# Starting the gate matrix of a dense expert layer after 45 tiles, with one weight unit behind each group of four tokens

## The chip, the core and the metric

The kernel runs on one core of a Trainium2 chip. The metric is device time in microseconds of one execution. The core has TensorE (matmuls), VectorE, ScalarE and GpSimd, which work at the same time and wait for each other through semaphores, and a queue of DMAs issued by SyncE. In the profile they are PE (PEld for its weight loads), DVE, ACT, POOL and SP.

## The reference, cut to what matters

Two layers of one model are followed by two layers of a second one, over 256 tokens of width 1024. The change lies in the second model's feed-forward part, `peer_ffn`, which runs once in each of its two layers:

```python
q = (t @ w_pq).reshape(T, 8, 2, 128)
s = einsum('thpk,hpnk->thpn', q, sub_keys)          # scores against 2 x 128 keys
top_s, top_i = top_k(s, 16)                         # per half
best_s, best_pos = top_k(top_s[0] + top_s[1], 16)   # 16 experts per head of 128*128
gate = softmax(best_s)
act = gelu(einsum('td,thkd->thk', t, expert_down[experts]))
out = einsum('thk,thkd->td', gate * act, expert_up[experts])
```

There are 16384 experts. The kernel gathers none of them: it computes all 128 x 128 of them for all 256 tokens, and multiplies by a gate that is zero where an expert was not picked.

## The kernel before

`peer` works through 272 weight units of 512 KB for each layer. Units 0 to 15 (`PQ`) give the queries, units 16 to 143 (up to `ND`) are the down projections of 128 expert tiles, and units 144 to 271 the up projections. Tile x is unit 16 + x. A unit passes these steps, over a ring of three buffers (`RING`):

- SP loads it into `raw`, once the slot's last reader, the low-part subtraction of unit i - 3, is done.
- `head(i)` on ScalarE rounds it to `hi`, once TensorE is through with unit i - 3.
- `lo` = raw - hi is computed by GpSimd for i < `BY_POOL` (16 + `FIRST` + 3), and by VectorE in `rest(i)` from there on.
- `down(n)` on TensorE makes 24 matmuls (8 slices by three hi/lo products) into one of four PSUM slots. It waits for lo of unit n.
- `take(n)` on ScalarE, once unit n is done, writes the gelu: into `A[:, x, :]` for x < `FIRST`, into the side buffer `B` for the staged tiles, and into the small buffer `gact` for all later tiles.

The gates are a matrix of 128 tiles by 256 tokens (with experts of a tile on the partitions), and they become known only when VectorE has finished the top-k and ScalarE an Exp. They are made in 64 groups of four tokens (`GROUPS`, `GROUP`):

- `gated(g)` on VectorE builds one-hot rows (`hot1` for three tokens, `hot2` for four); `gated_last(g)` on ScalarE makes the fourth row of `hot1`. There are three buffers of them (`HOTS`).
- `gates(g)` on TensorE makes four fp32 matmuls, recorded as eight, into one of four PSUM slots, `psW(g)`.
- `into_a(g)` on VectorE multiplies the tiles of `A` that already hold a gelu by their gates, for the four tokens. Then `to_a(g)` on ScalarE waits for it (`w_read_dve`) and copies the gates of all other tiles into `A`. A tile whose gelu comes later is multiplied into its gates afterwards.

Each engine's program is written out in a fixed order, so an instruction that waits holds up everything behind it on its engine. TensorE runs the units of 56 tiles, waits for the picks, transposes them (L2078), and goes through 64 groups; a staged unit follows some of them: 11 units (`STAGED`) spread evenly over the 64 groups by `staged_after`. ScalarE's loop for group g is `gated_last(g + 2)`, `to_a(g)`, and, where group g - 1 had a staged unit n, `take(n)` and `head(n + 3)`. VectorE's loop for group g is `gated(g)`, `into_a(g - 2)`, and, where group g - 4 had a staged unit n, `rest(n + 3)`. After the groups, one multiplication over all 11 staged tiles (L2363) and then `weigh(n)` for each later tile. The remaining 61 down units, and the 128 up units, run back to back.

In layer 0 of the two, SP also loads 48 rows of 512 KB for the next layer's modulation between the weight units, from unit `ADA_UNIT` on (`next_mod`), and VectorE reduces them.

Of the kernel before, what the change touches and what calls it, by code (L numbers as in the profile page):

```python
# [20 lines left out]
ALU = mybir.AluOpType  # L21
AX = mybir.AxisListType

P = 128
# [1814 lines left out]
PQ = 16  # L1839
ND = PQ + NE  # L1840
NU = ND + NE
FIRST = 56
STAGED = 11
GROUP = 4
GROUPS = T // GROUP
HOTS = 3
RING = 3
BY_POOL = PQ + FIRST + RING


def staged_after(g):

    n = (g + 1) * STAGED // GROUPS
    return PQ + FIRST + n - 1 if n > g * STAGED // GROUPS else None


ADA_UNIT = PQ + FIRST + STAGED + 8


def next_mod(i):  # L1860

    k = i - ADA_UNIT
    a = k * MODS // 176
    return a if 0 <= a < MODS and (k == 0 or (k - 1) * MODS // 176 < a) else None


NEXT_LOADS = [ND + 84 + 9 * k for k in range(4)]
# [2 lines left out]
def peer(nc, env, l, inp):  # L1870
# [9 lines left out]
    h_hi, h_lo = env["h_hi"], env["h_lo"]  # L1880
    pb = arena(nc, env["X_at"], tag)
    B_at = pb.at[0]
    B = pb("e_b", [P, STAGED, T])
    i1T, i2T, gT = (pb("e_" + n, [P, T]) for n in ("i1T", "i2T", "gT"))
    ngT = pb("e_ngT", [P, GROUPS])
    iota = pb("e_iota", [P, P])
# [44 lines left out]
    with ExitStack() as cx:  # L1931
# [1 line left out]
        ps = cx.enter_context(nc.psum_tensor("e_ps" + str(l), [P, 4, CH], F32))  # L1933
        names = """in_const in_keys diag_ready half_done tile_diag hv_ready h_lo_ready norm_mm lo_pool lo_dve unit_done psd_read score_mm sc_copied
            dve_step t_sub t_exp iv_ready picks_mm picks_copied hot1_ready hot2_ready hot1_act dist_ready neg_ready w_mm w_read_dve w_read_act
            staged_mult weighted g_hi_ready g_lo_ready gate_mm gate_ready prod_done x_done out_x in_crow in_ada ada_done""".split()
        S = {n: cx.enter_context(nc.semaphore("e_" + n + str(l))) for n in names}
        raw_in = [Q["raw0"], Q["raw1"], Q["raw2"]]
        psD = lambda n: psN[:, n % 4, 0:T]
# [13 lines left out]
        with nc.Block() as block:  # L1953

            @block.sync
            def _(sp):
                n1 = COFF["iota"][0]

                def load(i):
                    if i < ND:  # L1960
                        src = inp["down"][l * ND + i, :, :]
                    else:
                        src = inp["up"][l * NE + (i - ND), :, :]
                    lo_wait(sp, i - RING)
                    sp.dma_start(raw[:, i % RING, :], src).then_inc(raw_in[i % RING], 16)

                sp.dma_start(keys[:, :, :].rearrange("p g t -> p (g t)"), inp["keys"][l, :, :]).then_inc(S["in_keys"], 16)
                sp.dma_start(iota[:, :], inp["consts"][:, n1:n1 + P]).then_inc(S["in_const"], 16)
                for i in range(RING, NU):
                    if i == ADA_UNIT:  # L1970
                        sp.wait_ge(S["staged_mult"], 1)
                        if more:
                            sp.dma_start(c_row[:, :], inp["c_row"]).then_inc(S["in_crow"], 16)
                    if i == ADA_UNIT + 4:
                        sp.dma_start(Xr[:, :, :], x_dram).then_inc(G["in_x"], 16)
                    a = next_mod(i) if more else None
# [28 lines left out]
            def _(pe):  # L2005
# [62 lines left out]
                    scores(h - 1)  # L2068
                down(PQ)
                scores(7)  # L2070
                for n in range(PQ + 1, PQ + FIRST):
                    down(n)

                pe.wait_ge(S["sc_copied"], 8)
# [1 line left out]
                for i in range(3):  # L2076
                    for t in range(NT):
                        last = nc.tensor.transpose(ps[:, i, t * P:(t + 1) * P], iv[:, i, t, :], ident[:, :])  # L2078
                    last.then_inc(S["picks_mm"], 1)
                for g in range(GROUPS):  # L2080
                    gates(g)
                    n = staged_after(g)
                    if n is not None:
                        down(n)
                for n in range(PQ + FIRST + STAGED, ND):
                    down(n)

                pe.wait_ge(S["psd_read"], ND)
# [13 lines left out]
            def _(act):  # L2102
# [8 lines left out]
                def take(n):  # L2111
# [3 lines left out]
                    if x < 0:  # L2115
                        h, k = divmod(n, 2)
                        if h >= 2 and k == 0:
                            act.wait_ge(S["score_mm"], h - 1)
                        ins = nc.scalar.activation(qp[:, h % 2, k, :], psD(n), ACT.Copy)
                    elif x < FIRST:  # L2120
                        ins = nc.scalar.activation(A[:, x, :], psD(n), ACT.Gelu)
                    elif x < FIRST + STAGED:
                        if x == FIRST:
                            act.wait_ge(G["x_out"], 16 * (l + 2))
                        ins = nc.scalar.activation(B[:, x - FIRST, :], psD(n), ACT.Gelu)  # L2125
                    else:
                        w = x - FIRST - STAGED
                        if w >= 2:
                            act.wait_ge(S["weighted"], w - 1)
# [17 lines left out]

                def to_a(g):

                    act.wait_ge(S["w_read_dve"], g + 1)  # L2150
                    nc.scalar.activation(A[:, FIRST:NE, g * GROUP:(g + 1) * GROUP], psW(g)[:, FIRST:NE, :], ACT.Copy).then_inc(S["w_read_act"], 1)

                def weighted_head(x):

                    if x >= 2:
                        act.wait_ge(S["unit_done"], ND + x - 1)
                    if x < FIRST:
                        act.wait_ge(S["w_read_dve"], GROUPS)
                    elif x < FIRST + STAGED:
                        act.wait_ge(S["staged_mult"], 1)  # L2160
                    else:
                        act.wait_ge(S["weighted"], x - FIRST - STAGED + 1)
# [19 lines left out]
                for g in range(GROUPS):  # L2182
                    if g + 2 < GROUPS:
                        gated_last(g + 2)
                    to_a(g)
                    n = staged_after(g - 1) if g else None
                    if n is not None:
                        take(n)
                        head(n + RING)
                n = staged_after(GROUPS - 1)  # L2190
                take(n)
                head(n + RING)
                for n in range(PQ + FIRST + STAGED, ND):
                    take(n)
                    head(n + RING)
                    if n == ND - 2:
# [24 lines left out]
            def _(dve):  # L2221
# [67 lines left out]

                def into_a(g):  # L2290

                    dve.wait_ge(S["w_mm"], g + 1)
                    a = A[:, 0:FIRST, g * GROUP:(g + 1) * GROUP]
                    V.tensor_tensor(a, psW(g)[:, 0:FIRST, :], a, ALU.mult).then_inc(S["w_read_dve"], 1)  # L2294

                def rest(i):

# [14 lines left out]
                def weigh(n):  # L2312
                    x = n - PQ
                    dve.wait_ge(S["psd_read"], n + 1)
                    V.tensor_tensor(A[:, x, :], A[:, x, :], gact[:, (x - FIRST - STAGED) % 2, :], ALU.mult).then_inc(S["weighted"], 1)

                def weighted_rest(x):
                    dve.wait_ge(S["g_hi_ready"], x + 1)
# [23 lines left out]
                    V.tensor_copy(dst[:, :], ps[:, i, 0:T]).then_inc(S["picks_copied"], 1)  # L2342
                dve.wait_ge(S["picks_copied"], 3)

                dve.wait_ge(S["psd_read"], PQ + FIRST)
                for g in range(GROUPS):
                    gated(g)
                    if g >= 2:
                        into_a(g - 2)
                    n = staged_after(g - 4) if g >= 4 else None  # L2350
                    if n is not None:
                        rest(n + RING)
                into_a(GROUPS - 2)
                into_a(GROUPS - 1)
                for g in range(GROUPS - 4, GROUPS):
                    n = staged_after(g)
                    if n is not None:
                        rest(n + RING)
                dve.wait_ge(S["w_read_act"], GROUPS)
                first = PQ + FIRST + STAGED  # L2360
                dve.wait_ge(S["psd_read"], first)
                a = A[:, FIRST:FIRST + STAGED, :]
                V.tensor_tensor(a, a, B[:, :, :], ALU.mult).then_inc(S["staged_mult"], 1)  # L2363
                for n in range(first, ND):
                    weigh(n)
                    rest(n + RING)
                    modulation(n + 3)
# [171 lines left out]
```

## Time and profile before

| What | Value |
|---|---|
| median of 3 runs | 3156.9 us (3152.51 to 3158.22) |
| span of the profiled execution | 3155.8 us |
| TensorE matmuls busy | 2957.1 us, 94% |
| VectorE busy | 2309.0 us, 73% |
| ScalarE busy | 1480.3 us, 47% |
| GpSimd busy | 434.3 us, 14% |

The span is the time of the profiled execution as its records show it; it lies 1.1 us below the median of the runs. The two gate stages lie at 1484 to 1621 us and at 2487 to 2624 us. Busy shares over the whole span mix stages with different limits, so the rows below are of those stages. "Idle before" in a row is the time that the engine stood still ahead of the instruction, with what ended it.

### The profile page before, as it was taken

To read this page: it belongs to the slowest core of one execution; us is meant where nothing else is said; L and a number is where in the kernel's file an instruction comes from. 1 tells how busy PE (TensorE), PEld (TensorE's weight loads), DVE (VectorE), ACT (ScalarE), POOL (GpSimd) and SP (SyncE) were. 2 spreads that over 40 slices of the span, in tenths; PEclk is the share of its full clock that TensorE was granted. 3 is DMA by queue.
4 is the path that set the end of the run, shared out by engine and by line. 5 is a ranking of instruction groups with operands and counts; after the bars stand their busy time and mean duration, and the time that the engine had idled before them with its cause. 6 is when DMAs were issued, how large, how long until landed. Compare 5 with 4: busy or idle time off the path is not lost. (4 is left out here: it accounts for less than half of the span.)

```text
span 3155.8 us, 48924 instructions
## 1 busy us (share of the span) xinstructions
PE 2957.1 (94%) x19366; PEld 2700.1 (86%) x19366; DVE 2309.0 (73%) x4101; ACT 1480.3 (47%) x2301; POOL 434.3 (14%) x268
## 2 busy tenths in 40 slices
PE   6899998999999898999899999999899889999999
PEld 6798887878888787999789988888799879988887
DVE  4858996686899776894976677676599496556665
ACT  3354333434433344445654455554444564445554
POOL 0100000010000000697000000001189400000000
PEclk8999998999999999999999999999899999999999
DMA  6435554543455452555146677773255414555665
GB/s 198 161 127 184 204 201 147 199 171 128 173 200 200 154 202 91 166 183 167 46 145 233 221 245 247 273 264 127 101 165 181 131 41 161 184 179 195 192 194 164
DMA packets 125975, 547.96 MB, mean 174 GB/s; under 512 B 13715, under 2 KB 17972, under 8 KB 101300
## 3 DMA queue, kind: packets, MB, share of 16 engines
q1 hardware_dynamic: 125604, 544.30, 51.0%
q8 instruction: 155, 2.54, 0.3%
q14 instruction: 72, 0.59, 0.1%
q10 hardware_dynamic: 144, 0.52, 0.0%
HBM read 538.48 MB, written 6.29 MB: 173 GB/s over the span
## 5 line engine op out<-in xcount | busy, mean ns | idle before, releaser
L2018 PE MATMUL k_psN<-k_hhi,q_hi 128*128 128x256 f32 x2304 | 659.7, 286 | 0.9 <-ACT e_hv L2167 0.4
L2018 PE MATMUL k_psN<-k_hlo,q_hi 128*128 128x256 f32 x2304 | 653.7, 284 | 0.0
L2018 PE MATMUL k_psN<-k_hhi,q_lo 128*128 128x256 f32 x2304 | 653.5, 284 | 0.0
L2300 DVE TENSOR_TENSOR q_lo<-q_raw,q_hi 128x1024 fp32r<-128x1024 f32 x394 | 482.8, 1225 | 184.7 <-ACT q_hi L2109 183.7
L2109 ACT ACTIVATE q_hi<-q_raw 128x1024 fp32r<-128x1024 f32 x538 | 564.4, 1049 | 6.3 <-DMA q_raw<-down 3.7
L741 DVE TENSOR_TENSOR k_wlo<-k_raw,k_whi 128x2048 fp32r<-128x2048 f32 x158 | 361.1, 2289 | 151.0 <-ACT k_whi L568 150.9
L2018 PEld LDWEIGHTS k_psN<-k_hhi,q_hi 128*128 128x128 f32 x2304 | 445.1, 193 | 4.0 <-DVE k_hlo L2326 3.3
L2018 PEld LDWEIGHTS k_psN<-k_hlo,q_hi 128*128 128x128 f32 x2304 | 444.7, 193 | 0.0
L2018 PEld LDWEIGHTS k_psN<-k_hhi,q_lo 128*128 128x128 f32 x2304 | 443.9, 193 | 0.0
L568 ACT ACTIVATE k_whi<-k_raw 128x2048 fp32r<-128x2048 f32 x158 | 301.0, 1911 | 245.2 <-PE f_psA L420 106.7
L1999 POOL TENSOR_TENSOR q_lo<-q_raw,q_hi 128x1024 fp32r<-128x1024 f32 x144 | 370.2, 2582 | 83.6 <-ACT q_hi L2109 83.2
L420 PE MATMUL f_psA<-k_hhi,k_whi 128*128 128x256 f32 x1024 | 297.5, 291 | 24.7 <-DVE k_wlo L741 23.0
L2052 PE MATMUL e_ps<-q_hi,e_ghi 128*128 128x512 f32 x1024 | 315.5, 389 | 2.8 <-DVE e_glo L2319 2.8
L2052 PE MATMUL e_ps<-q_lo,e_ghi 128*128 128x512 f32 x1024 | 315.4, 389 | 0.0
L2052 PE MATMUL e_ps<-q_hi,e_glo 128*128 128x512 f32 x1024 | 315.1, 389 | 0.0
L420 PE MATMUL f_psA<-k_hlo,k_whi 128*128 128x256 f32 x1024 | 293.2, 286 | 0.0
L420 PE MATMUL f_psA<-k_hhi,k_wlo 128*128 128x256 f32 x1024 | 293.0, 286 | 0.0
L2163 ACT ACTIVATE e_ghi<-e_a 128x256 fp32r<-128x256 f32 x256 | 106.9, 418 | 340.4 <-PE e_ps L2052 340.4
L2052 PEld LDWEIGHTS e_ps<-q_hi,e_ghi 128*128 128x128 f32 x1024 | 192.0, 188 | 43.1 <-issue 3.5
L2052 PEld LDWEIGHTS e_ps<-q_lo,e_ghi 128*128 128x128 f32 x1024 | 192.2, 188 | 40.1
L2052 PEld LDWEIGHTS e_ps<-q_hi,e_glo 128*128 128x128 f32 x1024 | 192.2, 188 | 40.0
L420 PEld LDWEIGHTS f_psA<-k_hhi,k_whi 128*128 128x128 f32 x1024 | 200.4, 196 | 28.4 <-issue 25.7
(354 smaller groups left out, 5413.1 us busy)
## 6 DMA issues: line engine op xcount, KB each, us to landing
k_raw<-ws SPq DMA_DIRECT2D x180, 1024.0 KB, 4.8
q_raw<-down SPq DMA_DIRECT2D x288, 512.0 KB, 3.5
q_raw<-up SPq DMA_DIRECT2D x256, 512.0 KB, 4.2
k_x<-ada SPq DMA_DIRECT2D x48, 512.0 KB, 3.5
e_ada<-ada SPq DMA_DIRECT2D x48, 512.0 KB, 5.1
out<-k_x SPq DMA_DIRECT2D x3, 1024.0 KB, 3.9
k_x<-out SPq DMA_DIRECT2D x3, 1024.0 KB, 6.9
k_x<-x SPq DMA_DIRECT2D x2, 1024.0 KB, 5.9
```

What stands on the lines that cost most here:

```text
L420: last = nc.tensor.matmul(psA[:, n % 4, f * T:(f + 1) * T], w[:, c:c + P], x[:, kt, :], start=kt == 0 and i == 0, stop=kt == KT - 1 and i ...
L568: nc.scalar.activation(w_hi[:, g % NW, :], raw[:, g % NRAW, :], ACT.Copy).then_inc(G["hi_ready"], 1)
L741: V.tensor_tensor(w_lo[:, g % NRAW, :], raw[:, g % NRAW, :], w_hi[:, g % NW, :].bitcast(F32), ALU.subtract).then_inc(G["lo_ready"], 1)
L1999: nc.gpsimd.tensor_tensor(lo[:, i % RING, :], raw[:, i % RING, :], hi[:, i % RING, :].bitcast(F32), ALU.subtract).then_inc(S["lo_pool"], 1)
L2018: last = nc.tensor.matmul(psD(n), w, h, start=kt == 0 and i == 0, stop=kt == KT - 1 and i == 2)
L2052: last = nc.tensor.matmul(psY(t, c), g[:, b, tok], w[:, r, c * CH:(c + 1) * CH], start=x == 0 and i == 0, stop=x == NE - 1 and i == 2)
L2109: nc.scalar.activation(hi[:, i % RING, :], raw[:, i % RING, :], ACT.Copy).then_inc(Q["hi_ready"], 1)
L2163: nc.scalar.activation(g_hi[:, x % 2, :], A[:, x, :], ACT.Copy).then_inc(S["g_hi_ready"], 1)
L2300: V.tensor_tensor(lo[:, i % RING, :], raw[:, i % RING, :], hi[:, i % RING, :].bitcast(F32), ALU.subtract).then_inc(S["lo_dve"], 1)
```

## The change

- `FIRST` falls from 56 to 45, so the first gate group comes 11 units earlier. The transposes of the picks move ahead of the last of the 45 units.
- Behind each of the 64 groups stands one down unit (`INSIDE` = 64) in place of 11 units over all groups. 19 down units are left behind the stage in place of 61.
- The gelu of such a unit j (tile 45 + j) is split at token `gates_before(j)` = 4 (j + 2): tokens below go to the side buffer `B` (11 slots, used in turn) and are multiplied by the gates that already lie in `A` (`gate_early`, new, on VectorE); tokens above go straight to `A`, and `into_a` of later groups covers them. So `into_a(g)` covers 45 + g - 1 tiles and `to_a(g)` the rest; before, they covered 56 and 72 always.
- VectorE's loop for group g is `gated(g)`, `into_a(g - 2)`, `gate_early(g - 3)`, `rest(PQ + FIRST + g)`. ScalarE's is `gated_last(g + 2)`, `to_a(g)`, `take(PQ + FIRST + g - 1)`, `head(PQ + FIRST + g + 2)`.
- `BY_POOL` falls from 75 to 64. The single multiplication over the staged tiles goes, and with it 42 of the `weigh` operations.
- The 48 modulation rows start at unit 130 in place of 91, and lie over 138 units in place of 176.

```diff
-FIRST = 56
-STAGED = 11
+FIRST = 45
+SLOTS = 11
+INSIDE = GROUPS
+def gelu_tiles(g):
+    return FIRST + max(0, g - 1)
+def gates_before(j):
+    return min(T, GROUP * (j + 2))
-ADA_UNIT = PQ + FIRST + STAGED + 8
+ADA_UNIT = PQ + FIRST + INSIDE + 5
+ADA_SPAN = PQ + 2 * NE - 4 - ADA_UNIT
...
                     if i == ADA_UNIT:
-                        sp.wait_ge(S["staged_mult"], 1)
+                        sp.wait_ge(S["weighted"], INSIDE)
...
-                for n in range(PQ + 1, PQ + FIRST):
+                for n in range(PQ + 1, PQ + FIRST - 1):
                     down(n)
...
                     last.then_inc(S["picks_mm"], 1)
+                down(PQ + FIRST - 1)
                 for g in range(GROUPS):
                     gates(g)
-                    n = staged_after(g)
-                    if n is not None:
-                        down(n)
-                for n in range(PQ + FIRST + STAGED, ND):
+                    down(PQ + FIRST + g)
+                for n in range(PQ + FIRST + INSIDE, ND):
                     down(n)
...
-                    elif x < FIRST + STAGED:
-                        if x == FIRST:
+                    elif x < FIRST + INSIDE:
+                        j = x - FIRST
+                        ready = gates_before(j)
+                        if j == 0:
                             act.wait_ge(G["x_out"], 16 * (l + 2))
-                        ins = nc.scalar.activation(B[:, x - FIRST, :], psD(n), ACT.Gelu)
+                        if j >= SLOTS:
+                            act.wait_ge(S["weighted"], j - SLOTS + 1)
+                        ins = nc.scalar.activation(B[:, j % SLOTS, 0:ready], psD(n)[:, 0:ready], ACT.Gelu)
+                        if ready < T:
+                            ins = nc.scalar.activation(A[:, x, ready:T], psD(n)[:, ready:T], ACT.Gelu)
...
                 def to_a(g):
+                    x = gelu_tiles(g)
                     act.wait_ge(S["w_read_dve"], g + 1)
-                    nc.scalar.activation(A[:, FIRST:NE, g * GROUP:(g + 1) * GROUP], psW(g)[:, FIRST:NE, :], ACT.Copy).then_inc(S["w_read_act"], 1)
+                    nc.scalar.activation(A[:, x:NE, g * GROUP:(g + 1) * GROUP], psW(g)[:, x:NE, :], ACT.Copy).then_inc(S["w_read_act"], 1)
...
                     to_a(g)
-                    n = staged_after(g - 1) if g else None
-                    if n is not None:
+                    if g:
+                        n = PQ + FIRST + g - 1
                         take(n)
                         head(n + RING)
...
                 def into_a(g):
+                    x = gelu_tiles(g)
                     dve.wait_ge(S["w_mm"], g + 1)
-                    a = A[:, 0:FIRST, g * GROUP:(g + 1) * GROUP]
-                    V.tensor_tensor(a, psW(g)[:, 0:FIRST, :], a, ALU.mult).then_inc(S["w_read_dve"], 1)
+                    dve.wait_ge(S["psd_read"], PQ + x)
+                    a = A[:, 0:x, g * GROUP:(g + 1) * GROUP]
+                    V.tensor_tensor(a, psW(g)[:, 0:x, :], a, ALU.mult).then_inc(S["w_read_dve"], 1)
+                def gate_early(j):
+                    x, ready = FIRST + j, gates_before(j)
+                    dve.wait_ge(S["psd_read"], PQ + x + 1)
+                    a = A[:, x, 0:ready]
+                    V.tensor_tensor(a, a, B[:, j % SLOTS, 0:ready], ALU.mult).then_inc(S["weighted"], 1)
...
-                dve.wait_ge(S["psd_read"], PQ + FIRST)
-                for g in range(GROUPS):
-                    gated(g)
-                    if g >= 2:
+                for g in range(GROUPS + 3):
+                    if g < GROUPS:
+                        gated(g)
+                    if 2 <= g < GROUPS + 2:
                         into_a(g - 2)
-                    n = staged_after(g - 4) if g >= 4 else None
-                    if n is not None:
-                        rest(n + RING)
...
-                a = A[:, FIRST:FIRST + STAGED, :]
-                V.tensor_tensor(a, a, B[:, :, :], ALU.mult).then_inc(S["staged_mult"], 1)
-                for n in range(first, ND):
+                    if g >= 3:
+                        gate_early(g - 3)
+                        rest(PQ + FIRST + g - 3 + RING)
+                for n in range(PQ + FIRST + INSIDE, ND):
                     weigh(n)
```

## Rows read from the trace of the kernel before

**Rows 1.** The page: engines, busy us (share of span) x instructions.
```profile
PE 2957.1 (94%) x19366; PEld 2700.1 (86%) x19366; DVE 2309.0 (73%) x4101; ACT 1480.3 (47%) x2301; POOL 434.3 (14%) x268
```

**Rows 2.** Windows of layer 0: busy of PE, PEld, DVE, ACT, POOL; granted clock; DMA share; GB/s.
```profile
1440.00:1480.00 40.00, 40.00 (x336) 40.00 (x335) 1.10 (x3) 21.63 (x31) 32.34 (x14) 1.00 0.57 185
...
1500.00:1520.00 20.00, 16.16 (x119) 15.28 (x118) 18.95 (x53) 13.84 (x34) 0.00 (x0) 0.91 0.16 52
...
1640.00:1660.00 20.00, 20.00 (x169) 20.00 (x169) 12.36 (x17) 9.43 (x14) 0.00 (x0) 1.00 0.78 288
```

**Rows 3.** Groups by line, 1489 to 1622 us: busy, mean ns | idle before <- releasers.
```profile
L2039 PE MATMUL e_ps<-e_hot,e_hot 128*128 128x128 f32 x512 | 73.5, 300 | 27.6 <-DVE e_hot L2286 13.4 <-ACT e_hot L2146 12.3 <-ACT e_a L2151 1.5
...
L2283 DVE TENSOR_SCALAR e_hot<-e_iota,e_i1T,e_gT 128x128 f32<-128x128 f32 x189 | 53.9, 344 | 0.0
...
L2286 DVE TENSOR_TENSOR e_hot<-e_iota,e_i2T 128x512 f32<-128x512 f32 x63 | 43.4, 689 | 0.0
```

**Rows 4.** Timeline, ScalarE, gelus around both gate stages: start, length, idle before.
```profile
1481.11 0.39 ACT L2121 ACTIVATE e_a<-k_psN 128x256 f32<-128x256 f32 x1 [1.55 <-PE k_psN L2018]
...
1483.99 0.38 ACT L2121 ACTIVATE e_a<-k_psN 128x256 f32<-128x256 f32 x1 [1.55 <-PE k_psN L2018]
...
1620.58 0.38 ACT L2130 ACTIVATE e_gact<-k_psN 128x256 f32<-128x256 f32 x1 [1.55 <-PE k_psN L2018]
...
2487.34 0.38 ACT L2121 ACTIVATE e_a<-k_psN 128x256 f32<-128x256 f32 x1 [1.55 <-PE k_psN L2018]
...
2624.07 0.38 ACT L2130 ACTIVATE e_gact<-k_psN 128x256 f32<-128x256 f32 x1 [1.55 <-PE k_psN L2018]
```

**Rows 5.** Timeline, VectorE, inside the gate stage.
```profile
1514.06 0.39 DVE L2294 TENSOR_TENSOR e_a<-e_ps,e_a 128x224 f32<-128x224 f32 x1 [0.93 <-PE e_ps L2039]
...
1516.15 1.23 DVE L2300 TENSOR_TENSOR q_lo<-q_raw,q_hi 128x1024 fp32r<-128x1024 f32 x1
...
1517.29 0.85 DVE L2283 TENSOR_SCALAR e_hot<-e_iota,e_i1T,e_gT 128x128 f32<-128x128 f32 x3
...
1518.66 0.39 DVE L2294 TENSOR_TENSOR e_a<-e_ps,e_a 128x224 f32<-128x224 f32 x1
```

**Rows 6.** Timeline, ScalarE, at the same place.
```profile
1514.48 0.41 ACT L2151 ACTIVATE e_a<-e_ps 128x288 f32<-128x288 f32 x1 [1.46 <-DVE e_a L2294]
...
1514.79 0.38 ACT L2125 ACTIVATE e_b<-k_psN 128x256 f32<-128x256 f32 x1
...
1515.06 1.06 ACT L2109 ACTIVATE q_hi<-q_raw 128x1024 fp32r<-128x1024 f32 x1
```

**Rows 7.** Timeline, TensorE: three groups' gate matmuls back to back.
```profile
1524.39 2.84 PE L2039 MATMUL e_ps<-e_hot,e_hot 128*128 128x128 f32 x24
```

**Rows 8.** Groups by form: the same kinds of operation at other sizes.
```profile
L1543 ACT ACTIVATE s_tmp<-s_psA 128x128 f32<-128x128 f32 x4 | 0.9, 274 | 6.9 <-PE s_psA L1422 6.9
...
L2135 ACT ACTIVATE e_sc<-e_ps 128x512 f32<-128x512 f32 x16 | 9.6, 598 | 8.2 <-PE e_ps L2027 8.2
...
L2393 DVE TENSOR_TENSOR e_prod<-e_ps,e_gate 128x512 f32<-128x512 f32 x8 | 5.3, 685 | 3.3 <-PE e_ps L2052 3.3
...
L2315 DVE TENSOR_TENSOR e_a<-e_a,e_gact 128x256 f32<-128x256 f32 x122 | 51.8, 425 | 71.6 <-ACT e_gact L2130 71.6
```

**Rows 9.** Timeline of layer 0 where the gate stage starts: TensorE, VectorE, GpSimd.
```profile
1483.80 0.81 PE L2078 MATMUL e_ps<-k_ident,e_iv 128*128 128x128 f32 x6
...
1489.04 5.54 PE L2039 MATMUL e_ps<-e_hot,e_hot 128*128 128x128 f32 x32 [4.43 <-DVE e_hot L2286]
...
1485.34 3.00 DVE L2283 TENSOR_SCALAR e_hot<-e_iota,e_i1T,e_gT 128x128 f32<-128x128 f32 x3
...
1478.25 9.49 POOL L1999 TENSOR_TENSOR q_lo<-q_raw,q_hi 128x1024 fp32r<-128x1024 f32 x4 [1.97 <-ACT q_hi L2109]
```

**Rows 10.** Timeline of layer 1: end of the top-k on VectorE, ScalarE's gelu nearby.
```profile
2442.62 1.27 DVE L2335 TENSOR_TENSOR e_iv<-e_bv 128x256 f32<-128x256 f32 x1
...
2444.14 0.38 ACT L2121 ACTIVATE e_a<-k_psN 128x256 f32<-128x256 f32 x1 [1.55 <-PE k_psN L2018]
```

More of the change, by code:

```diff
@@ L1848 @@
 BY_POOL = PQ + FIRST + RING
-def staged_after(g):
-    n = (g + 1) * STAGED // GROUPS
-    return PQ + FIRST + n - 1 if n > g * STAGED // GROUPS else None
-ADA_UNIT = PQ + FIRST + STAGED + 8
+INSIDE = GROUPS
[5 more added lines that the diff above has]
+ADA_SPAN = PQ + 2 * NE - 4 - ADA_UNIT
 def next_mod(i):
     k = i - ADA_UNIT
-    a = k * MODS // 176
-    return a if 0 <= a < MODS and (k == 0 or (k - 1) * MODS // 176 < a) else None
+    a = k * MODS // ADA_SPAN
+    return a if 0 <= a < MODS and (k == 0 or (k - 1) * MODS // ADA_SPAN < a) else None
 NEXT_LOADS = [ND + 84 + 9 * k for k in range(4)]
@@ L1882, in peer @@
     B_at = pb.at[0]
-    B = pb("e_b", [P, STAGED, T])
+    B = pb("e_b", [P, SLOTS, T])
     i1T, i2T, gT = (pb("e_" + n, [P, T]) for n in ("i1T", "i2T", "gT"))
@@ L1935, in peer @@
             dve_step t_sub t_exp iv_ready picks_mm picks_copied hot1_ready hot2_ready hot1_act dist_ready neg_ready w_mm w_read_dve w_read_act
-            staged_mult weighted g_hi_ready g_lo_ready gate_mm gate_ready prod_done x_done out_x in_crow in_ada ada_done""".split()
+            weighted g_hi_ready g_lo_ready gate_mm gate_ready prod_done x_done out_x in_crow in_ada ada_done""".split()
         S = {n: cx.enter_context(nc.semaphore("e_" + n + str(l))) for n in names}
@@ L2121, in take @@
                         ins = nc.scalar.activation(A[:, x, :], psD(n), ACT.Gelu)
-                    elif x < FIRST + STAGED:
-                        if x == FIRST:
+                    elif x < FIRST + INSIDE:
+                        j = x - FIRST
+                        ready = gates_before(j)
+                        if j == 0:
                             act.wait_ge(G["x_out"], 16 * (l + 2))
-                        ins = nc.scalar.activation(B[:, x - FIRST, :], psD(n), ACT.Gelu)
+                        if j >= SLOTS:
[3 more added lines that the diff above has]
+                            ins = nc.scalar.activation(A[:, x, ready:T], psD(n)[:, ready:T], ACT.Gelu)
                     else:
-                        w = x - FIRST - STAGED
+                        w = x - FIRST - INSIDE
                         if w >= 2:
-                            act.wait_ge(S["weighted"], w - 1)
+                            act.wait_ge(S["weighted"], INSIDE + w - 1)
                         ins = nc.scalar.activation(gact[:, w % 2, :], psD(n), ACT.Gelu)
@@ L2156, in weighted_head @@
                         act.wait_ge(S["unit_done"], ND + x - 1)
-                    if x < FIRST:
+                    if x < FIRST + INSIDE:
                         act.wait_ge(S["w_read_dve"], GROUPS)
[L2159 to L2162, printed above, removed]
+                    if x >= FIRST:
+                        act.wait_ge(S["weighted"], x - FIRST + 1)
                     nc.scalar.activation(g_hi[:, x % 2, :], A[:, x, :], ACT.Copy).then_inc(S["g_hi_ready"], 1)
@@ L2185, in _ @@
                     to_a(g)
-                    n = staged_after(g - 1) if g else None
-                    if n is not None:
+                    if g:
+                        n = PQ + FIRST + g - 1
                         take(n)
                         head(n + RING)
[L2190 to L2193, printed above, removed]
+                for n in range(PQ + FIRST + INSIDE - 1, ND):
                     take(n)
@@ L2314, in weigh @@
                     dve.wait_ge(S["psd_read"], n + 1)
-                    V.tensor_tensor(A[:, x, :], A[:, x, :], gact[:, (x - FIRST - STAGED) % 2, :], ALU.mult).then_inc(S["weighted"], 1)
+                    V.tensor_tensor(A[:, x, :], A[:, x, :], gact[:, (x - FIRST - INSIDE) % 2, :], ALU.mult).then_inc(S["weighted"], 1)
                 def weighted_rest(x):
@@ L2343, in _ @@
                 dve.wait_ge(S["picks_copied"], 3)
-                dve.wait_ge(S["psd_read"], PQ + FIRST)
-                for g in range(GROUPS):
-                    gated(g)
-                    if g >= 2:
+                for g in range(GROUPS + 3):
+                    if g < GROUPS:
+                        gated(g)
+                    if 2 <= g < GROUPS + 2:
                         into_a(g - 2)
-                    n = staged_after(g - 4) if g >= 4 else None
-                    if n is not None:
-                        rest(n + RING)
[L2353 to L2361, printed above, removed]
-                a = A[:, FIRST:FIRST + STAGED, :]
-                V.tensor_tensor(a, a, B[:, :, :], ALU.mult).then_inc(S["staged_mult"], 1)
-                for n in range(first, ND):
+                    if g >= 3:
+                        gate_early(g - 3)
+                        rest(PQ + FIRST + g - 3 + RING)
+                for n in range(PQ + FIRST + INSIDE, ND):
                     weigh(n)
```

## The prediction

> **What bounds the kernel now.** I read the page first: TensorE is busy 94% of the span, no other engine above 73% [rows 1]. So a change to the order of the work pays only where TensorE stands still. The windows say where. Ahead of the gates it is busy for all of 40 us, and behind them for all of 20, with the DMA engines at 288 GB/s; between them, in the gate stage, it has 16.16 us of 20 at a granted clock of 0.91, while VectorE has 18.95 [rows 2]. The groups by line agree: the gate matmuls stood still 27.6 us, for one-hot rows of VectorE and of ScalarE, and VectorE was never idle ahead of its own one-hot work [rows 3]. The stage before is bound by VectorE, and TensorE has room in it.
>
> How much room: outside the stage, units follow each other every 2.88 us (1481.11 to 1483.99) [rows 4]. From the gelu of unit 71 to that of unit 83 are 136.59 us in layer 0 and 136.73 in layer 1 [rows 4]. Twelve units are 34.6 of them. So the gate stage adds **102.1 us** to the down units, per layer. Three groups' gate matmuls take 2.84 us [rows 7], so a group is 0.9 to 0.95 and I take 0.9: 64 groups are 58 us. The other 44 us of each layer are TensorE's waits and its time at half clock. They are what putting 64 units into the stage could win.
>
> **The change part by part.** Units and gate matmuls are the same in number. A step of TensorE becomes one group and one unit, 0.9 + 2.88 = 3.78 us. What counts is whether the other engines deliver a step in that time. Added up as busy time they would: VectorE has about 1.37 + 0.4 + 0.3 + 1.14 = 3.2 us a step, ScalarE no more than that. But the written order makes a circle out of them, and I cost the circle.
>
> In step g, VectorE does `gated(g)`, `into_a(g - 2)`, `gate_early(g - 3)` and `rest(61 + g)`. That last one needs `head(61 + g)`, which stands on ScalarE behind `to_a(g - 2)` and `take(58 + g)`; and `to_a(g - 2)` waits for the `into_a(g - 2)` of the very same VectorE step. So VectorE stands still while ScalarE does three things in a row, then does `rest`, and only then begins `gated(g + 1)`. Behind `rest` are queued all one-hot rows and the next `into_a`, and for them wait TensorE and ScalarE. Before, `rest` came one step later than this (unit of group g - 4, not g - 3), so `head` was done when it was reached.
>
> Each link of the circle has its row:
> - `into_a` start to `to_a` start: 1514.06 to 1514.48, 0.42 us [rows 5, 6].
> - `to_a` to the gelu: 1514.48 to 1514.79, 0.31 [rows 6].
> - gelu to `head`: 1514.79 to 1515.06, 0.27 [rows 6].
> - `head` to `rest`: 1515.06 to 1516.15, 1.09 [rows 5, 6].
> - `rest` to `gated`: 1516.15 to 1517.29, 1.14 [rows 5].
> - `gated` to the next `into_a`: 1517.29 to 1518.66, 1.37 [rows 5].
>
> Their sum is 4.60 us, all from one place in the trace. Now the new sizes. `into_a` covers 45 to 107 tiles, 76 on average, 304 columns in place of 224; two PSUM reads of VectorE at 224 and 512 columns differ by 297 ns [rows 5, 8], 1.03 ns a column, so it is 0.08 longer. `to_a` has 208 columns in place of 288; two of ScalarE's at 128 and 512 differ by 324 ns [rows 8], 0.84 a column, so it is 0.07 shorter. The split makes two gelus of one over the same 256 columns. A gelu is 0.38 long and the next operation starts after 0.27, so 0.11 overlap [rows 6]; the slope above leaves 0.17 of fixed time in an operation, of which 0.06 shows. The trace has no split gelu; I bound its cost by nothing below and by a whole further 0.27 above, and take 0.09, since the fixed part is what a second one adds. `gate_early` (0.425 us at its largest, 256 columns [rows 8]) lies in the 1.09 us that `head` takes; were that cover gone, it would add 0.3. The added waits on `psd_read` and `weighted` are for work of an earlier step and cost nothing. The circle: 4.60 + 0.08 - 0.07 + 0.09 = **4.70 us**, against TensorE's 3.78. TensorE waits 0.92 us a step for `lo`.
>
> By the Trainium skill ("ScalarE: Activation LUTs", section "What ACT_TABLE_LOAD costs") an ACTIVATE with immediate scale and bias has 186 ns of fixed time and two in a row overlap by 93, so the split costs 0.093 us; the rows here have 0.17 and 0.11, and either way the step stays at 4.7.
>
> **The start of the stage.** Call E the time at which unit 60 ended before, 11 x 2.88 = 31.7 us ahead of unit 71. The top-k must be done by then: in layer 1 its last operation ends at 2443.9, and ScalarE's gelu ahead of the Exp would be the one at 2444.14, with `head` behind it [rows 10]. So the Exp finds its input with some 1.6 us to spare, and moving it costs nothing. Before, from the transposes to the first one-hot row is 1483.80 to 1485.34, 1.54 us, and from there to the first gate matmul 3.70, since three rows took 3.00 us beside GpSimd's subtractions [rows 9] where they take 0.85 alone [rows 5]. Transposes now stand ahead of unit 60, so the first gate group can go at E - 2.88 + 1.54 + 3.70 = E + 2.4. GpSimd's last subtraction may slow the second group's rows too, by up to 2 us, still ahead of TensorE, which wants them at E + 6.2. VectorE's steps 1 and 2 end near E + 7.4, and step 3 (1.37 to `into_a`, then 2.2 to `rest`, then 1.14) has lo of unit 64 at E + 12.1. TensorE wants it at 2.4 + 4 x 0.9 + 3 x 2.88 = E + 14.6, so it runs free at first and is caught after three steps.
>
> **The sum.** Lo of unit 124 comes at E + 12.1 + 60 x 4.70 = E + 294.1. The next two steps have no `gated`, 3.33 each, then TensorE needs 2.88: unit 126 ends at E + 303.6, and from there on units follow every 2.88 as before. Units 61 to 126 alone are 66 x 2.88 = 190.1. So the stage adds 113.5 us where it added 102.1: 11.4 worse per layer, **22.8 us** for both. Put otherwise: beside 58 us of gate matmuls the stage held 44 us of waits and slow clock, and now holds 55, nearly all of it 60 steps with 0.92 us of waiting each.
>
> The rest is at no cost. 42 `weigh` and the one large multiplication go from VectorE behind the stage, where TensorE was never short. The modulation rows of layer 0 lie closer, 1.35 loads of 512 KB per 2.88 us or 245 GB/s, and 288 ran with TensorE full [rows 2]; SP's wait ahead of unit 130's load is for `gate_early` of the last unit, which precedes the subtraction that the load waits for anyway. I allow up to 5 us there. GpSimd hands over 11 subtractions to VectorE; they are in the circle.
>
> The profiled execution was 3155.8 us, so I get 3178.6 for one like it; the median of the runs is 1.1 above, and I say **3179 us**, 0.7% slower. Break-even is a step of 4.70 - 11.4/60 = 4.51 us, a little under what the six rows give without any addition.
>
> **Rivals.**
> - *TensorE sets the step* (the other side). If `rest` did not find itself behind `to_a` of its own step, say because ScalarE runs ahead in a way that I misread, the step is 3.78: the stage ends at 2.4 + 64 x 3.78 + 5.8 = E + 250.1, adds 60.0, and wins 42.1 per layer: 3157 - 84 = **3073 us**. For it speaks that the busy sums are at 3.2; against it, that `to_a` sits idle for `into_a` in the trace already and that both orders are fixed. It decides as soon as the step is under 4.51.
> - *The clock falls.* TensorE now stands still for 0.9 us in every step. In the stage before, with more idle time, the granted clock was 0.91 [rows 2], part of it at 1.2 GHz. At 0.91 a step of TensorE is 4.2 us and still under 4.70: nothing changes. Below 0.80 TensorE is the bound again. At 0.75 the step is 5.04 and the time 3179 + 2 x 60 x 0.34 = **3220 us**. Against it: TensorE is busy four fifths of each step, more evenly than before. The Trainium skill ("TensorE: Matmul & The Clock Gate", section "A second HAM failure mode: psum-queue depth-cycling") tells of frequent short idle times between groups of matmuls that make the clock go up and down; the trace of before agrees that this stage is where it does.
> - *The change is worth nothing either way*: a step near 4.5, because some link overlaps that I added up. Then 3150 to 3163.
>
> **Chances and range.** The circle as costed 0.80, the clock 0.07, TensorE's step 0.07, no change 0.06. Within the circle, the split at nothing gives 4.61 and 3168; the split at 0.27 gives 4.88 and 3201. With the start off by 2 us a layer and the modulation rows' 5, the range is 3163 to 3205. A difference under 0.2% (6 us) is about what runs of this kernel can't tell from none. Slower by more than that 0.87, within it 0.06, faster 0.07.
>
> **What would show it.** Right: in the gate stage VectorE's `lo` subtraction waits each time for ScalarE's `head`, some 1.1 us less `gate_early` plus the `to_a` and gelu ahead of it; it starts every 4.7 us; TensorE's first down matmul of each unit waits 0.9 us for VectorE; VectorE is busy about 70% of the stage, not 95%; the stage from the first gate matmul to the last is about 290 us; granted clock near 1. Wrong: units every 3.8 us with VectorE waiting for TensorE, or clock rows of 0.8 and less. What would make it wrong is above all the length of the step, as 0.1 us in it is 12 us of the result.

## The result and the profile after

| | before | after |
|---|---|---|
| median | 3154.7 us (4 runs, 3145.62 to 3158.22) | 3173.72 us (4 runs, 3170.88 to 3176.06) |
| span of the profiled execution | 3155.8 us | 3171.7 us |

The ratio is 1.0065, with a 95% interval of 1.0047 to 1.0083: the change makes the kernel slower by 15 to 26 us. Forecast were 3179 us and a range of 3163 to 3205.

The page of the kernel after. Columns as in [rows 1]; the other rows are groups by line, busy and mean ns | idle before, with who ended it:

```profile
PE 2952.3 (93%) x19366; PEld 2685.6 (85%) x19366; DVE 2337.2 (74%) x4165; ACT 1471.0 (46%) x2425; POOL 380.7 (12%) x246
...
L2026 PE MATMUL k_psN<-k_hhi,q_hi 128*128 128x256 f32 x2304 | 669.0, 290 | 72.9 <-DVE q_lo L2319 71.9
...
L2319 DVE TENSOR_TENSOR q_lo<-q_raw,q_hi 128x1024 fp32r<-128x1024 f32 x416 | 509.6, 1225 | 213.4 <-ACT q_hi L2116 212.8
```

TensorE's busy time is about what it was (2957.1 us before). But the first matmul of a down unit now has 72.9 us of idle time ahead of it, 71.9 of them ended by VectorE's low-part subtraction. That subtraction itself stood still 213.4 us over the whole kernel, 212.8 of them for ScalarE's rounding, against 184.7 in all before. In the gate stage before, TensorE's waits were those of the gate matmuls for one-hot rows [rows 3].

Two windows of the stage, columns as in [rows 2]:

```profile
1500.00:1520.00 20.00, 16.89 (x134) 16.02 (x134) 13.81 (x33) 10.12 (x25) 0.00 (x0) 1.00 0.33 107
...
1600.00:1620.00 20.00, 17.45 (x141) 16.68 (x140) 13.71 (x30) 10.58 (x28) 0.00 (x0) 1.00 0.38 127
```

TensorE has 16.9 to 17.5 us of 20 with the clock at full, where it had 16.16 at 0.91. VectorE fell from 18.95 to 13.8. No engine is busy all of the time, and all of them wait: from 1490 to 1740 us TensorE is busy 86%, VectorE 71% and ScalarE 51%. The waits from 1480 to 1740 us say for whom (total us, times, longest):

```profile
ACT e_a L2166 <- DVE e_a L2306: 123.0, 55, 2.3
...
DVE e_a L2313 <- ACT e_a L2139: 41.8, 56, 0.8
...
DVE q_lo L2319 <- ACT q_hi L2116: 36.0, 56, 0.8
...
PE k_psN L2026 <- DVE q_lo L2319: 34.9, 55, 0.7
```

ScalarE's `to_a` waits for VectorE's `into_a`, VectorE's `gate_early` and `rest` wait for ScalarE's gelu and `head`, TensorE waits for `rest`, each some 55 times in 260 us: once a step. The timeline of VectorE shows one step:

```profile
1604.50 0.47 DVE L2306 TENSOR_TENSOR e_a<-e_ps,e_a 128x304 f32<-128x304 f32 x1
...
1605.72 0.30 DVE L2313 TENSOR_TENSOR e_a<-e_a,e_b 128x132 f32<-128x132 f32 x1 [0.75 <-ACT e_a L2139]
...
1606.66 1.23 DVE L2319 TENSOR_TENSOR q_lo<-q_raw,q_hi 128x1024 fp32r<-128x1024 f32 x1 [0.64 <-ACT q_hi L2116]
...
1607.80 0.85 DVE L2293 TENSOR_SCALAR e_hot<-e_iota,e_i1T,e_gT 128x128 f32<-128x128 f32 x3
...
1609.17 0.47 DVE L2306 TENSOR_TENSOR e_a<-e_ps,e_a 128x308 f32<-128x308 f32 x1
```

and that of ScalarE what lies in its gaps:

```profile
1605.00 0.34 ACT L2166 ACTIVATE e_a<-e_ps 128x208 f32<-128x208 f32 x1 [2.23 <-DVE e_a L2306]
...
1605.24 0.28 ACT L2137 ACTIVATE e_b<-k_psN 128x132 f32<-128x132 f32 x1
...
1605.40 0.28 ACT L2139 ACTIVATE e_a<-k_psN 128x124 f32<-128x124 f32 x1
...
1605.56 1.07 ACT L2116 ACTIVATE q_hi<-q_raw 128x1024 fp32r<-128x1024 f32 x1
```

From `into_a` at 1604.50 the next engine is ScalarE: `to_a` 1605.00, two gelus 1605.24 and 1605.40, `head` 1605.56. Then VectorE again: `rest` 1606.66, one-hot rows 1607.80, and `into_a` 1609.17. The step is 4.67 us, and wherever one of the two stands still in it, the other is at work.

The gelus that frame the stages, as in [rows 4], are those of units 60 and 126 in either layer:

```profile
1451.18 0.38 ACT L2128 ACTIVATE e_a<-k_psN 128x256 f32<-128x256 f32 x1 [2.19 <-PE k_psN L2026]
...
1753.53 0.38 ACT L2144 ACTIVATE e_gact<-k_psN 128x256 f32<-128x256 f32 x1 [1.94 <-PE k_psN L2026]
...
2462.07 0.38 ACT L2128 ACTIVATE e_a<-k_psN 128x256 f32<-128x256 f32 x1 [2.20 <-PE k_psN L2026]
...
2763.43 0.38 ACT L2144 ACTIVATE e_gact<-k_psN 128x256 f32<-128x256 f32 x1 [1.93 <-PE k_psN L2026]
```

They are 302.35 us apart in layer 0 and 301.36 in layer 1. With the 0.8 us of transposes that stand ahead of unit 60, and less 190.1 us for 66 units, the stage adds 113.1 and 112.1 us, where it added 102.1. That is 21.0 us for both layers, which the ratio agrees with. The two spans differ by only 15.9. Around the stages the profiled execution after happens to be ahead: unit 60's gelu less the transposes is at 1450.4, where before 1483.99 - 31.7 = 1452.3, which is 1.9 us; and 3.5 us come back between the stages (2462.07 - 0.8 is 5.6 us behind 2487.34 - 31.7, where unit 126 had been 9.1 behind). Part of the latter is a wait at the start of the up units: between the stages TensorE waited 2.2 us for the first weighted tiles before (two waits, the longer 1.7), and waits 0.6 after.

### The profile page after: what moved, and what is told of

Read it like the earlier page. It is cut to its first block and busy times, and to the rows that moved or that the text cites. A ratio compares the mean times of both kernels' runs of the same rounds, so it can differ in the third digit from the quotient of the medians.

```text
span 3171.7 us, 49236 instructions
## 1 busy us (share of the span) xinstructions
PE 2952.3 (93%) x19366; PEld 2685.6 (85%) x19366; DVE 2337.2 (74%) x4165; ACT 1471.0 (46%) x2425; POOL 380.7 (12%) x246
## 5 line engine op out<-in xcount | busy, mean ns | idle before, releaser
L2026 PE MATMUL k_psN<-k_hhi,q_hi 128*128 128x256 f32 x2304 | 669.0, 290 | 72.9 <-DVE q_lo L2319 71.9
L2319 DVE TENSOR_TENSOR q_lo<-q_raw,q_hi 128x1024 fp32r<-128x1024 f32 x416 | 509.6, 1225 | 213.4 <-ACT q_hi L2116 212.8
L2007 POOL TENSOR_TENSOR q_lo<-q_raw,q_hi 128x1024 fp32r<-128x1024 f32 x122 | 316.9, 2612 | 76.3 <-ACT q_hi L2116 76.1
```

Source lines behind the costliest of these rows:

```text
L2007: nc.gpsimd.tensor_tensor(lo[:, i % RING, :], raw[:, i % RING, :], hi[:, i % RING, :].bitcast(F32), ALU.subtract).then_inc(S["lo_pool"], 1)
L2026: last = nc.tensor.matmul(psD(n), w, h, start=kt == 0 and i == 0, stop=kt == KT - 1 and i == 2)
L2319: V.tensor_tensor(lo[:, i % RING, :], raw[:, i % RING, :], hi[:, i % RING, :].bitcast(F32), ALU.subtract).then_inc(S["lo_dve"], 1)
```

## Experiments

The kernel before had a median of 3148.0 us beside the first four and 3152.24 beside the last three, so the ratios, not the microseconds, are compared where little is at stake. A ratio stands with its 95% interval.

**1. The subtraction one step later.** Only VectorE's order is changed:

```diff
-                for g in range(GROUPS + 3):
+                for g in range(GROUPS + 4):
...
-                    if g >= 3:
-                        gate_early(g - 3)
-                        rest(PQ + FIRST + g - 3 + RING)
+                    if g >= 4:
+                        gate_early(g - 4)
+                        rest(PQ + FIRST + g - 4 + RING)
```

> The changed kernel with gate_early and rest one VectorE step later (group g - 4 in place of g - 3), the same instructions otherwise. Theory of the circle: head has been done by the time rest is reached, nothing of ScalarE lies in VectorE's step any more, the step falls from 4.67 to TensorE's own 3.8 us, 60 steps and two layers of 0.87 us are 104 us, so about 3070 us, 0.973 of before. Rival, the added work itself costs (the split gelus, more VectorE operations, port or DMA contention while units and gates run together): the step stays near 4.6 and the time within 10 us of 3174.

Measured: 3070.92 us (3069.6 to 3074.88, 5 runs), ratio 0.9759 [0.9745, 0.9772]. VectorE's `into_a` twice, its one wait in the stage, and the window at the same place:

```profile
1602.99 0.51 DVE L2306 TENSOR_TENSOR e_a<-e_ps,e_a 128x336 f32<-128x336 f32 x1 [0.53 <-PE e_ps L2047]
...
1606.75 0.51 DVE L2306 TENSOR_TENSOR e_a<-e_ps,e_a 128x340 f32<-128x340 f32 x1 [0.53 <-PE e_ps L2047]
```

```profile
DVE e_a L2306 <- PE e_ps L2047: 36.9, 59, 1.7
```

```profile
1600.00:1620.00 20.00, 20.00 (x172) 20.00 (x171) 17.44 (x37) 13.03 (x34) 0.00 (x0) 1.00 0.40 133
```

The step is 3.76 us, VectorE now waits for TensorE (0.53 us here), and TensorE is busy for all of 20 us. The same split gelus, `gate_early` and subtractions are there, one for each group. So the added work costs nothing that shows here; its place in the order cost about 100 us.

**2. The mechanism alone, in the kernel before.** Eleven staged units as before, their subtraction one group sooner:

```diff
-                    n = staged_after(g - 4) if g >= 4 else None
+                    n = staged_after(g - 3) if g >= 3 else None
...
-                for g in range(GROUPS - 4, GROUPS):
+                for g in range(GROUPS - 3, GROUPS):
```

> The kernel before with one thing of the change alone: rest of a staged unit one group sooner (g - 3 in place of g - 4), still 11 units. Theory of the circle: at each of the 11 units VectorE stands still for 0.42 + 0.31 + 0.27 + 1.09 less the 0.30 of into_a, 1.8 us; that is 20 us per layer where VectorE sets the pace, less where TensorE does, so 3180 to 3194 us. Rival, the lag is not what matters and only the number of units per group is: 3155, no change.

Measured: 3190.8 us (3188.44 to 3191.73, 4 runs), ratio 1.0133 [1.0118, 1.0149], 42 us. At a staged unit VectorE does this:

```profile
1607.19 0.39 DVE L2294 TENSOR_TENSOR e_a<-e_ps,e_a 128x224 f32<-128x224 f32 x1 [0.56 <-PE e_ps L2039]
...
1609.28 1.23 DVE L2300 TENSOR_TENSOR q_lo<-q_raw,q_hi 128x1024 fp32r<-128x1024 f32 x1 [1.69 <-ACT q_hi L2109]
```

It stands still for 1.69 us between `into_a` and `rest`. From 1485 to 1650 us, in and just behind layer 0's stage:

```profile
DVE q_lo L2300 <- ACT q_hi L2109: 22.3, 14, 3.8
```

Of these, ten waits are of 1.69 us each, one behind each of the first ten staged units: 16.9 us that the kernel before did not have. The longest, 3.8, is the one at the end of the stage, which was there before too, with 4.8; three waits of at most 0.5 us lie behind the stage. From the gelu of unit 71 to that of unit 83 it is 18.3 us longer than before in layer 0 (154.87 in place of 136.59) and 18.1 in layer 1, so the ten waits are nearly all of it, and the two layers are 36.4 of the 42 us. TensorE's granted clock was lower as well, 0.76 to 0.90 in the windows of 20 us from 1500 to 1620; what that added is not shown by itself, and is at most what the ten waits leave. The number of units per group is thus not needed for the loss: ten such waits per layer cost more than the whole change does.

**3. More of ScalarE inside the circle.** No work is added:

```diff
-                    if g + 2 < GROUPS:
-                        gated_last(g + 2)
                     to_a(g)
+                    if g + 2 < GROUPS:
+                        gated_last(g + 2)
```

> The changed kernel with ScalarE's gated_last(g + 2) moved from ahead of to_a(g) to behind it, between to_a and the gelu. No work is added, and ScalarE is idle half of the stage. Theory of the circle: its 0.83 us (0.43 to the second operation, 0.40 to the next) come into each step, 4.67 becomes 5.50, and the time 3174 + 2 x 60 x 0.83 = 3274 us. Rival, the pace is set by an engine's busy time or by TensorE: no change, 3174.

Measured: 3275.12 us (3273.58 to 3276.65, 2 runs), ratio 1.0402 [1.0383, 1.0421]. ScalarE:

```profile
1604.59 0.36 ACT L2166 ACTIVATE e_a<-e_ps 128x224 f32<-128x224 f32 x1 [3.03 <-DVE e_a L2306]
...
1605.67 0.25 ACT L2137 ACTIVATE e_b<-k_psN 128x116 f32<-128x116 f32 x1
...
1610.08 0.36 ACT L2166 ACTIVATE e_a<-e_ps 128x220 f32<-128x220 f32 x1 [3.03 <-DVE e_a L2306]
```

`to_a` to the gelu is 1.08 us where it was 0.24, and the next `to_a` comes 5.49 us after the last. An engine that is busy half the time helps to set the pace: 0.83 us of its work, moved from a place where it had time to spare to one inside the circle, cost about 100 us.

**4. One operation more per split.**

```diff
                         if ready < T:
-                            ins = nc.scalar.activation(A[:, x, ready:T], psD(n)[:, ready:T], ACT.Gelu)
+                            mid = (ready + T) // 2
+                            nc.scalar.activation(A[:, x, ready:mid], psD(n)[:, ready:mid], ACT.Gelu)
+                            ins = nc.scalar.activation(A[:, x, mid:T], psD(n)[:, mid:T], ACT.Gelu)
```

> The changed kernel with the second gelu of each split unit cut in two halves, so three operations over the same 256 columns. It doubles the cost of the split. Theory: an operation's fixed part that shows is 0.06 to 0.09 us, the step goes from 4.67 to 4.73 to 4.76, the time to 3181 to 3185 us. Rival, a further operation costs its whole 0.27: 3206; or nothing, since it overlaps: 3174.

Measured: 3184.74 us (3179.31 to 3187.34, 4 runs), ratio 1.011 [1.0094, 1.0125], against 1.0065 for the change. ScalarE's `to_a`, then the last two of the three gelus and `head`, and the next `to_a`:

```profile
1604.94 0.35 ACT L2168 ACTIVATE e_a<-e_ps 128x212 f32<-128x212 f32 x1 [2.23 <-DVE e_a L2308]
...
1605.34 0.23 ACT L2140 ACTIVATE e_a<-k_psN 128x64 f32<-128x64 f32 x1
...
1605.44 0.24 ACT L2141 ACTIVATE e_a<-k_psN 128x64 f32<-128x64 f32 x1
...
1605.55 1.08 ACT L2116 ACTIVATE q_hi<-q_raw 128x1024 fp32r<-128x1024 f32 x1
...
1609.67 0.34 ACT L2168 ACTIVATE e_a<-e_ps 128x208 f32<-128x208 f32 x1 [2.23 <-DVE e_a L2308]
```

The gelus start 0.10 and 0.11 apart for 64 columns each, 0.21 together, where the one of 124 columns took 0.16. The step is 4.73 us. So an operation more costs 0.05 to 0.06 us, the low end of what was expected and a little under the prediction's 0.09. Over 64 units and two layers that is 7 us; the medians differ by 11 and the ratios by 14, with some 7 us of uncertainty. The traces account for more: from the gelu of unit 60 to that of unit 126 it is 3.9 us longer than in the kernel after in layer 0, which is the step, and 6.8 in layer 1. There 3.0 us are lost before the circle starts: the first one-hot rows, beside GpSimd's subtractions throughout, take 6.60 us in place of 3.24, and the first gate group waits 4.6 us for VectorE in place of 2.7 for ScalarE. VectorE's rows there:

```profile
2466.31 6.60 DVE L2295 TENSOR_SCALAR e_hot<-e_iota,e_i1T,e_gT 128x128 f32<-128x128 f32 x3
```

Experiment 1 has the same longer start in layer 1 (4.6 us), so it does not come of the third gelu.

**5. Only the subtraction later.** `gate_early` stays at group g - 3:

```diff
-                for g in range(GROUPS + 3):
+                for g in range(GROUPS + 4):
...
-                    if g >= 3:
-                        gate_early(g - 3)
-                        rest(PQ + FIRST + g - 3 + RING)
+                    if 3 <= g < GROUPS + 3:
+                        gate_early(g - 3)
+                    if g >= 4:
+                        rest(PQ + FIRST + g - 4 + RING)
```

> The changed kernel with rest alone one VectorE step later; gate_early stays where the change put it. Theory: this takes head (1.09 us) out of the circle and leaves the gelus in it, since gate_early waits for them. The trace of the changed kernel gives 1.22 from into_a to gate_early, then gate_early 0.23, rest 1.14 and gated 1.37: a step of 3.96 us, a little above TensorE's 3.77. So 3071 + 2 x 60 x 0.19 = 3094 us, with VectorE still waiting for the gelu. Rival, any lag of rest is enough and the step is TensorE's: 3071; or gate_early was as much in the way as head: above 3120.

Measured: 3093.37 us (3089.18 to 3096.36, 4 runs), ratio 0.9812 [0.9796, 0.9827].

```profile
1603.65 0.49 DVE L2306 TENSOR_TENSOR e_a<-e_ps,e_a 128x328 f32<-128x328 f32 x1
...
1604.87 0.32 DVE L2313 TENSOR_TENSOR e_a<-e_a,e_b 128x156 f32<-128x156 f32 x1 [0.73 <-ACT e_a L2139]
...
1605.11 1.22 DVE L2319 TENSOR_TENSOR q_lo<-q_raw,q_hi 128x1024 fp32r<-128x1024 f32 x1
...
1607.62 0.49 DVE L2306 TENSOR_TENSOR e_a<-e_ps,e_a 128x332 f32<-128x332 f32 x1
```

`gate_early` waits 0.73 us for the gelu, `rest` for nothing, and the step is 3.97 us, 0.2 above TensorE's. From `gate_early` to `rest` it is 0.24 us where it was 0.94, since `head` no longer lies between them, and these 0.70 us are the whole difference to 4.67.

**6. The circle opened on ScalarE's side.** VectorE's lag stays as the change has it:

```diff
-                    to_a(g)
                     if g:
                         n = PQ + FIRST + g - 1
                         take(n)
                         head(n + RING)
+                    to_a(g)
...
                     dve.wait_ge(S["psd_read"], PQ + x + 1)
+                    dve.wait_ge(S["w_read_act"], min(j + 2, GROUPS))
```

> The changed kernel, VectorE's lag as the change has it, but ScalarE does take and head ahead of to_a in each step, and gate_early waits for to_a as well. Theory: what matters is that ScalarE's work for rest does not stand behind a wait for the same VectorE step. The circle that is left is into_a, to_a, gate_early, rest, gated: 0.50 + 0.3 + 0.23 + 1.14 + 1.37 = 3.55 us, under TensorE's 3.77, so about 3071 us as in the first experiment. Rival, only a longer lag helps, since head of this step cannot be ready in time: near 3174.

Measured: 3071.62 us (3070.16 to 3074.3, 4 runs), ratio 0.9743 [0.9728, 0.9758]. VectorE, then ScalarE:

```profile
1604.43 0.50 DVE L2306 TENSOR_TENSOR e_a<-e_ps,e_a 128x332 f32<-128x332 f32 x1
...
1605.63 1.22 DVE L2320 TENSOR_TENSOR q_lo<-q_raw,q_hi 128x1024 fp32r<-128x1024 f32 x1
...
1608.20 0.51 DVE L2306 TENSOR_TENSOR e_a<-e_ps,e_a 128x336 f32<-128x336 f32 x1
```

```profile
1603.54 0.30 ACT L2137 ACTIVATE e_b<-k_psN 128x160 f32<-128x160 f32 x1 [1.19 <-PE k_psN L2026]
...
1604.97 0.32 ACT L2166 ACTIVATE e_a<-e_ps 128x180 f32<-128x180 f32 x1
```

The step is 3.77 us with the lag unchanged. The gelu now waits for TensorE alone and is done before `into_a` begins, and `rest` waits for nothing; `gate_early` waits 0.46 us for `to_a`, which fits in. So `head` of this step can be ready in time; it was only queued behind a wait.

**7. The start of the stage.** Experiment 1's order, and in addition:

```diff
-BY_POOL = PQ + FIRST + RING
+BY_POOL = PQ + FIRST
...
+                rest(PQ + FIRST)
                 for i, dst in enumerate((i1T, i2T, gT)):
...
+                    if g < 2:
+                        rest(PQ + FIRST + 1 + g)
...
                 for n in range(PQ + FIRST):
+                    if n == PQ + FIRST - 1:
+                        act.wait_ge(S["picks_copied"], 3)
...
+                        gated_last(0)
+                        gated_last(1)
```

with the write of `ngT` and its wait where the last dots are, and the same ScalarE lines behind the loop taken out.

> The first experiment's kernel, and the start of the stage closed up: VectorE in place of GpSimd subtracts for units 61 to 63, one ahead of the picks and one behind each of the first two groups, so that GpSimd is done when the one-hot rows are built; ScalarE builds its first two rows ahead of the gelu and head of unit 60. In the first experiment TensorE waits 2.7 us at the start of the stage in layer 0 and 4.6 in layer 1. Theory: both go, with at most 2 us of slow clock behind them in each layer, so 7 to 11 us less than the first experiment, 0.973 of before. Rival: VectorE's three subtractions or the earlier wait of ScalarE come to stand in the way, and the gain is under 3 us.

Measured: 3064.91 us (3060.9 to 3066.71, 5 runs), ratio 0.9721 [0.9708, 0.9735], 2.8% faster than before; 6 us less than experiment 1 by the medians and 12 by the ratios. TensorE's window over the start of layer 0's stage, and VectorE there:

```profile
1450.00:1460.00 10.00, 10.00 (x88) 10.00 (x87) 9.41 (x24) 6.85 (x17) 0.00 (x0) 1.00 0.49 161
```

```profile
1446.34 2.15 DVE L2320 TENSOR_TENSOR q_lo<-q_raw,q_hi 128x1024 fp32r<-128x1024 f32 x1 [2.86 <-ACT q_hi L2116]
...
1449.52 0.86 DVE L2294 TENSOR_SCALAR e_hot<-e_iota,e_i1T,e_gT 128x128 f32<-128x128 f32 x3
```

TensorE is busy throughout at full clock, and the first three one-hot rows take 0.86 us in place of 3.25. Of the waits of 2.7 and 4.6 us at the starts of the two stages in experiment 1, none and 0.4 us are left. This is the best version of the study.

## Why the prediction was right

- **What bounds the stage, 102.1 us added per layer.** It stands. With the circle gone TensorE has no wait between its units (experiment 1), so the room was there, and most of the 42 us a layer that the rival *TensorE sets the step* promised were to be had. From unit 60's gelu to unit 126's are 249.73 and 253.60 us in experiment 1, so the stage adds 60.4 and 64.3 us where the rival had 60.0, and some 80 of its 84 us are won. That 3070.92 and 3071.62 lie so near its 3073 is in part luck, as the kernel before ran at 3148.0 and 3152.24 beside them and not at 3157: the ratios, 0.9759 and 0.9743, are worth 76 and 81 us.
- **The circle of 4.70 us.** Measured 4.67 over 60 steps: the subtraction of unit 64 starts at 1462.26 and that of unit 124 at 1742.48 in layer 0. Each link was in the trace of before and returned: 0.50, 0.24, 0.32, 1.10, 1.14, 1.37, from the rows above. The longer `into_a` and the shorter `to_a` cancelled as worked out. The split was put at 0.09 and is 0.05: the two gelus take 0.32 where one took 0.27 [rows 6], and experiment 4 gives 0.06 for the next. That `head` covers `gate_early` is so: `rest` waits 0.64 us more behind it. Of the signs that were named, TensorE's wait for `lo` is smaller by the rows than the 0.9 us forecast, 34.9 / 55 = 0.63 us each, though the step is longer than that of experiment 1 by 0.91; the other 0.28 us lie in rows of matmuls that TensorE shows as busy.
- **It is the order and not an engine.** Experiments 2, 3, 5 and 6 shift it by the links alone: into the kernel before, longer by 0.83, shorter by the 0.70 that `head` had added, and open.
- **The start, E + 2.4.** This term was mis-sized, in both layers. E, unit 60's end less the transposes, is near 1450.3, and the first gate group goes at 1453.81, E + 3.5. I had followed VectorE's rows and not ScalarE's, which came last. ScalarE first, then TensorE in layer 0 and in layer 1, one window of TensorE in layer 0 (its busy time; granted clock; DMA share; GB/s), then VectorE's one-hot rows of two groups, the subtractions of units 64 and 124, and that of unit 64 in layer 1:

```profile
1451.46 1.05 ACT L2116 ACTIVATE q_hi<-q_raw 128x1024 fp32r<-128x1024 f32 x1
...
1453.18 0.49 ACT L2160 ACTIVATE e_hot<-e_hot,e_gT,e_ngT 128x128 f32<-128x128 f32 x1
```

```profile
1453.81 2.05 PE L2047 MATMUL e_ps<-e_hot,e_hot 128*128 128x128 f32 x8 [2.67 <-ACT e_hot L2160]
...
2464.71 1.13 PE L2047 MATMUL e_ps<-e_hot,e_hot 128*128 128x128 f32 x8 [2.67 <-ACT e_hot L2160]
```

```profile
1454.00:1455.00 1.00, 1.00 (x5) 0.50 0.52 209
```

```profile
1448.99 3.25 DVE L2293 TENSOR_SCALAR e_hot<-e_iota,e_i1T,e_gT 128x128 f32<-128x128 f32 x3
...
1452.77 2.88 DVE L2293 TENSOR_SCALAR e_hot<-e_iota,e_i1T,e_gT 128x128 f32<-128x128 f32 x3
...
1462.26 1.23 DVE L2319 TENSOR_TENSOR q_lo<-q_raw,q_hi 128x1024 fp32r<-128x1024 f32 x1 [0.78 <-ACT q_hi L2116]
...
1742.48 1.23 DVE L2319 TENSOR_TENSOR q_lo<-q_raw,q_hi 128x1024 fp32r<-128x1024 f32 x1 [0.52 <-ACT q_hi L2116]
...
2472.18 1.23 DVE L2319 TENSOR_TENSOR q_lo<-q_raw,q_hi 128x1024 fp32r<-128x1024 f32 x1 [0.78 <-ACT q_hi L2116]
```

  Behind unit 60 ScalarE still has its gelu, `head(63)`, `ngT` and its own one-hot row to do, and TensorE waits 2.67 us for them. By itself this cost nothing: in layer 1, with E near 2461.2 and the same start at E + 3.5, the lo of unit 64 is done at 2473.41, E + 12.2, as forecast (E + 12.1). In layer 0 it was done at 1463.49, E + 13.2, because TensorE's granted clock fell to 0.50 (1.2 GHz) near the end of the wait and stayed there from about 1453.4 to 1456.6: the first gate group took 2.05 us there and 1.13 in layer 1, and VectorE's second `into_a` had to wait 0.88 us for TensorE. No term of the forecast had this. Why the same wait did not bring the clock down in layer 1 is open. That GpSimd's last subtraction (1452.58 to 1455.05) would slow the second group's rows was right: 2.88 us for three.
- **The sum.** 113.5 us were forecast for the stage and 113.1 and 112.1 came. The shorter step makes it 60 x 0.03 = 1.8 us less in either layer, and in layer 0 the slow clock at the start gives 1.0 back. 22.8 us were forecast for both layers, 21.0 follow from the traces, and 15 to 26 from the ratio.
- **The clock.** From 1490 to 1740 us it was 1.00, though TensorE stood still once a step; the rival did not come true. Only the 3 us at the start of layer 0's stage were at 1.2 GHz. The 5 us allowed for the modulation rows were not needed.

What stays open is small: 3.5 us between the two stages, of which 1.6 are named, and why GpSimd's subtractions stand beside the first one-hot rows of layer 1 longer in some runs (3.24 us for three rows in the kernel after, 6.60 in experiment 4).

## What to carry to other kernels

Adding up busy times tells whether a step could fit; whether it does is told by following one step through the fixed orders: if engine A waits for B's result of this step and B's work for it stands behind a wait for A in this same step, the links add up and both engines look idle. One step of lag on one engine opens it, and so does moving the wait behind the work on the other. The links can be read from the old trace wherever they already follow each other once. At the start of such a stage, follow every engine that the first instruction waits for, and not only the busiest.

## What the runs showed of the hardware

A further ScalarE operation on part of the same columns cost 0.05 to 0.06 us, though each of them lasts 0.23 to 0.28. TensorE's granted clock stayed at 1.00 from 1490 to 1740 us with 0.6 to 0.7 us of standing still in each 4.67, while in the stage before, where TensorE waited up to 1.4 us between bunches of gate groups, it was 0.91 from 1500 to 1520 us [rows 2]. After one wait of 2.67 us it fell to 0.50 for some 3 us in layer 0, and after an equal one in layer 1 it did not. VectorE's one-hot rows took 3.25 and 2.88 us for three partly beside GpSimd's subtractions, 6.60 wholly beside them (experiment 4, layer 1), and 0.85 alone, and its subtraction 2.15 in place of 1.23 (1446.34 in experiment 7), when GpSimd was at work for its first half.
